# Tokens of a mixture of experts carried as DRAM rows instead of by selection products

**Profile.** One profiled execution on the slowest core, in us unless ns is written; L12 is line 12 of the kernel. 1 busy time (PEld: TensorE's weight loads), 2 busy tenths in 40 slices (PEclk: granted clock), 3 DMA queues, 4 the chain that ended last, 5 costly groups with the idle time before them and its releaser, 6 DMA issues.

```text
span 2120.9 us, 24636 instructions
## 1 busy us (share of the span) xinstructions
PE 1999.7 (94%) x9771; PEld 1616.1 (76%) x9771; DVE 1562.0 (74%) x1706; ACT 1298.4 (61%) x1541; POOL 25.4 (1%) x20
## 2 busy tenths in 40 slices
PE   5999999989989999899699999999999999999997
PEld 2666689977778888677587787878878787787875
DVE  6567578745655544566598998989989898998985
ACT  5366365545644443555376776867767676776864
POOL 1000000000000000000000000000000000000000
PEclk8999999999999999899799999999999999999999
DMA  9367445544245555243298998989989898998983
GB/s 336 126 230 266 160 158 193 185 159 139 103 171 183 180 190 186 99 154 125 80 331 335 356 375 304 377 318 361 371 309 373 323 358 326 354 370 307 373 325 116
DMA packets 249881, 534.68 MB, mean 252 GB/s; under 512 B 8306, under 2 KB 44146, under 8 KB 249632
## 3 DMA queue, kind: packets, MB, share of 16 engines
q1 hardware_dynamic: 248368, 528.91, 69.5%
q0 software_dynamic: 720, 2.88, 0.4%
q10 hardware_dynamic: 672, 1.25, 0.2%
HBM read 531.93 MB, written 1.06 MB: 251 GB/s over the span
## 4 chain that ended last, share of the span: by engine, by line
PE 82%; DVE 11%; ACT 4%; issue 2%; DMA 1%; ACTq 0%; SPq 0%; DVEq 0%
PE main L486 73%; DVE wlo L1555 5%; PE X L486 4%; PE Y L486 3%; ACT whi L1205 1%; PE Y L985 1%; DMA raw<-in_ada_w 1%; ACT xn L1236 1%; DVE al L1546 1%; PE X L985 0%; DVE work L1946 0%; DVE work L1829 0%; DVE work L1841 0%; DVE xn L1530 0%; DVE work L1843 0%
## 5 line engine op out<-in xcount | busy, mean ns | idle before, releaser
L1555 DVE TENSOR_TENSOR wlo<-raw,whi 128x1024 fp32r<-128x1024 f32 x994 | 1178.2, 1231 | 256.8 <-ACT whi L1205 249.0
L1205 ACT ACTIVATE whi<-raw 128x1024 fp32r<-128x1024 f32 x994 | 995.0, 1053 | 445.4 <-PE main L486 368.2
L486 PE MATMUL main<-whi,al 128*128 128x512 f32 x1504 | 599.8, 399 | 28.6 <-DVE al L1546 7.9
L486 PE MATMUL main<-whi,ah 128*128 128x512 f32 x1504 | 590.9, 393 | 0.0
L486 PE MATMUL main<-wlo,ah 128*128 128x512 f32 x1504 | 590.3, 392 | 0.0
L486 PEld LDWEIGHTS main<-whi,al 128*128 128x128 f32 x1504 | 285.8, 190 | 90.5 <-issue 33.5
L486 PEld LDWEIGHTS main<-whi,ah 128*128 128x128 f32 x1504 | 285.3, 190 | 61.2
L486 PEld LDWEIGHTS main<-wlo,ah 128*128 128x128 f32 x1504 | 286.2, 190 | 57.4
L486 PE MATMUL main<-whi,gl 128*128 128x512 f32 x560 | 223.6, 399 | 12.8 <-DVE wlo L1555 12.8
L486 PE MATMUL main<-whi,gh 128*128 128x512 f32 x560 | 221.3, 395 | 0.0
L486 PE MATMUL main<-wlo,gh 128*128 128x512 f32 x560 | 221.2, 395 | 0.0
(11 more groups left out here) (252 smaller groups left out, 1430.1 us busy)
## 6 DMA issues: line engine op xcount, KB each, us to landing
raw<-in_moe_w SPq DMA_DIRECT2D x338, 1024.0 KB, 6.0
raw<-in_dense_w SPq DMA_DIRECT2D x42, 1024.0 KB, 5.0
raw<-in_w_in SPq DMA_DIRECT2D x40, 1024.0 KB, 5.2
raw<-in_ada_w SPq DMA_DIRECT2D x24, 1024.0 KB, 7.1
raw<-in_w_up SPq DMA_DIRECT2D x22, 1024.0 KB, 5.2
raw<-in_w_down SPq DMA_DIRECT2D x11, 1024.0 KB, 4.9
raw<-in_w_o SPq DMA_DIRECT2D x8, 1024.0 KB, 5.3
raw<-in_ple_gate_w SPq DMA_DIRECT2D x8, 1024.0 KB, 5.4
```

Of the source, the lines that this page charges most:

```text
L486: ins = nc.tensor.matmul(out, lhsT, rhs, start=start, stop=stop)
L1205: fn(whi[:, s, half], raw[:, r, half], ACT.Copy).then_inc(sem, 1)
L1555: last = V.tensor_tensor(wlo[:, s, half], raw[:, r, half], whi[:, s, half].bitcast(F32), ALU.subtract)
```

**Starting point.**

| | before |
|---|---|
| median of 3 runs | 2120.51 us |
| the profiled execution, its span | 2122.64 us, 2120.9 us |
| TensorE matmuls (PE) busy | 1999.7 us, 94% |
| VectorE (DVE) busy | 1562.0 us, 74% |
| ScalarE (ACT) busy | 1298.4 us, 61% |
| GpSimd (POOL) busy | 25.4 us, 1% |
| DMA | 534.68 MB, mean 252 GB/s |
| loads of the experts' weights | 338 of 1024.0 KB, median 6.0 us to landing |
| granted TensorE clock, mean | 0.981 |

**Reference program.**

```python
def swiglu(x, w1, w3, w2):
    return (jax.nn.silu(x @ w1) * (x @ w3)) @ w2

def moe_swiglu(x, router_w, w1, w3, w2):
    xt = x.reshape(bsz * s_len, d)                 # 256 x 1024
    logits = (xt @ router_w).astype(jnp.float32)   # 256 x 8
    top_vals, top_idx = lax.top_k(logits, TOP_K)   # TOP_K = 2
    gates = jax.nn.softmax(top_vals, axis=-1)
    combine = jnp.sum(jax.nn.one_hot(top_idx, N_EXPERTS, dtype=jnp.float32)
                      * gates[..., None], axis=1).astype(x.dtype)
    out = jnp.zeros_like(xt)
    for e in range(N_EXPERTS):
        out = out + combine[:, e:e + 1] * swiglu(xt, w1[e], w3[e], w2[e])
    return out.reshape(bsz, s_len, d)
```

**Change tried.**

- Tokens to slots: GpSimd computes for each token and choice a row number, stores the normed tokens to DRAM, and writes each token's row to its two slots in a DRAM array with four indirect DMAs (rows of unused slots are zeroed beforehand). From the second expert on SyncE loads an expert's 128 rows, ahead of unit 20 of the expert before, and TensorE turns them with 8 transposes (`turn_rows`) instead of the selection product. The first expert still uses the product.
- Results back: each expert's output is stored as 128 DRAM rows, without weights. During the last expert GpSimd fetches every token's rows with indirect DMAs, and VectorE adds them to `h` with the token's two shares. The scatter product remains for the last expert alone.
- Gate and up units now hold 256 rows of 1024 columns (2 rows in each partition) and not 512 rows of 512, and serve two blocks at a time (`hidden` by pairs; the seventh block as before); two blocks are turned together.
- ScalarE and VectorE split units further ahead before they turn to a result, and the low part of the tokens is computed by VectorE.
- The second pass keeps the old way.

The diff, cut to its core:

```diff
+            def turn_rows():
+
+                for c in range(KD):
+                    last = tr(wide[0][:, c * P:(c + 1) * P], xn[:, 0, c * P:(c + 1) * P], ident)
+                last.then_inc(e_filled[X], 1)
+
...
-                def hidden(s, name, n):
-                    o = take(name, n)
-                    for kh in range(2):
-                        w = eunit(s + kh, 4, 512)
-                        for k in range(4):
-                            kk = 4 * kh + k
-                            last = mm3(o[:, :], (xh[:, kk, :], xl[:, kk, :]), cut(w, slice(None), k), kk == 0, kk == KD - 1)
+                def hidden(name, p):
+
+                    ns = range(2 * p, min(2 * p + 2, NF))
+                    kc = 8 // (2 * len(ns))
+                    os = [take(name, n) for n in ns]
+                    s = hidden_unit(2 * p, name)
+                    for q in range(KD // kc):
+                        w = eunit(s + q, kc, 512 * len(ns))
+                        for j, o in enumerate(os):
+                            for k in range(kc):
+                                kk = kc * q + k
+                                last = mm3(o[:, :], (xh[:, kk, :], xl[:, kk, :]),
+                                           cut(w, slice(None), k, slice(j * 512, (j + 1) * 512)), kk == 0, kk == KD - 1)
+                            if kk == KD - 1:
+                                full(last, name, ns[j])
                         free_units()
-                    full(last, name, n)
-
-                def turn(n):
-
-                    b, count = e_count(i, "up", n)
-                    pe.wait_ge(e_drained[b], count)
-                    o = take("turn", n)
-                    for c in range(4):
-                        last = tr(o[:, c * P:(c + 1) * P], hm[:, n % 2, c * P:(c + 1) * P], ident)
-                    full(last, "turn", n)
+
+                def turn(p):
+
+                    ns = range(2 * p, min(2 * p + 2, NF))
+                    for n in ns:
+                        b, count = e_count(it, odd, "up", n)
+                        pe.wait_ge(e_drained[b], count)
+                    o = take("turn", p)
+                    for n in ns:
+                        for c in range(4):
+                            at = 4 * (n % 2) + c
+                            last = tr(o[:, at * P:(at + 1) * P], hm[:, n % 2, c * P:(c + 1) * P], ident)
+                    full(last, "turn", p)
...
-                for n in range(NF):
-                    hidden(4 * n, "gate", n)
-                    if n == 0:
-
-                        pe.wait_ge(e_drained[2], i * E_USES[2] + 1)
-                        pe.wait_ge(e_drained[3], i * E_USES[3] + 1)
-                        for tt in range(TT):
-                            take("rows", tt)
-                            full(scatter(tt), "rows", tt)
-                        o = take("share")
-                        for tt in range(TT):
-                            last = tr(o[:, tt * P:(tt + 1) * P], pshare[:, tt, :], ident)
-                        full(last, "share")
+                for p in range(NP + 1):
+                    hidden("gate", p)
+                    if p == 0:
+                        if over:
+                            pe.wait_ge(e_drained[2], i * E_USES[2] + 1)
+                            pe.wait_ge(e_drained[3], i * E_USES[3] + 1)
+                            for tt in range(TT):
+                                take("rows", tt)
+                                full(scatter(tt), "rows", tt)
+                        if over or last_one:
+                            if last_one:
+                                pe.wait_ge(share_ready, 1)
+                            o = take("share")
+                            for tt in range(TT):
+                                last = tr(o[:, tt * P:(tt + 1) * P], pshare[:, tt, :], ident)
+                            full(last, "share")
                     else:
-                        turn(n - 1)
-                    hidden(4 * n + 2, "up", n)
+                        turn(p - 1)
+                    hidden("up", p)
...
-                    if t % 2 == 0:
-                        b, count = e_count(i, "turn", t // 2)
+                    if t % 4 == 0:
+                        b, count = e_count(it, odd, "turn", t // 4)
                         pe.wait_ge(e_drained[b], count)
                     if t == 1:
-                        turn(NF - 1)
-                    if t == 5:
-                        pe.wait_ge(e_pick, i + 2)
+                        turn(NP)
+                    if t == 5 and over:
+                        pe.wait_ge(e_pick, it * 2 + (odd - EXPERTS + 3))
                         take("gather")
                         gather()
-
+                    elif t == 5 and not last_one:
+                        pe.wait_ge(x_rows, 16 * (i + 1))
+                        take("gather")
+                        turn_rows()
...
-                if s < 4 * NF:
+                if s < 8 * NP:
+                    w = a["moe_w1_2" if s % 8 < 4 else "moe_w3_2"][0]
+                    src = w[e, (s % 4) * 256:(s % 4 + 1) * 256, (s // 8) * D:(s // 8 + 1) * D]
+                elif s < 4 * NF:
                     w = a["moe_w1_2" if s % 4 < 2 else "moe_w3_2"][0]
                     src = w[e, (s % 2) * 512:(s % 2 + 1) * 512, (s // 4) * 512:(s // 4 + 1) * 512]
                 else:
...
-                sp.dma_start(slot(n, 4, 512), expert_unit(0, s)).then_inc(raw_loaded[n % RAW], 16)
-
+                sp.dma_start(slot(n, 2, D), expert_unit(0, s)).then_inc(raw_loaded[n % RAW], 16)
+            def expert_rows(i):
+
+                if i == 1:
+                    sp.wait_ge(zeroed_rows, 32)
+                    sp.wait_ge(x_scattered, 16 * 5)
+                sp.wait_ge(e_filled[X], 1 if i == 1 else e_count((i - 2) // 2, i % 2, "gather")[1])
+                sp.dma_start(xn[:, 0, :], x_slots[i * P:(i + 1) * P, :]).then_inc(x_rows, 16)
...
+            def pair_units(it, over):
                 for pos in range(2, 2 * UE + 2):
-                    e = it * 2 + (pos // UE - first)
+                    e = it * 2 + pos // UE
                     if pos >= 2 * UE:
                         e = (it * 2 + 2) % EXPERTS
+                    elif not over and pos % UE == 20 and e < EXPERTS - 1:
+                        expert_rows(e + 1)
                     n = NU + pos
-                    sp.wait_ge(lo_ready, it * (2 * UE) + (NS + pos - RAW + 1))
...
+            def zero_rows(rows):
+                return bass.AP(tensor=a["zero_row"].tensor, offset=a["zero_row"].offset, ap=[[0, rows], [1, D]])
+
+            pool.wait_ge(*h_ready.after(2, TT - 1))
+            pool.dma_start(x_slots[P:EXPERTS * P, :], zero_rows((EXPERTS - 1) * P)).then_inc(zeroed_rows, 16)
+            pool.dma_start(y_slots[(EXPERTS - 1) * P:EXPERTS * P, :], zero_rows(P)).then_inc(zeroed_rows, 16)
...
+            pool.wait_ge(chosen_slots, 1)
+            then(G.tensor_tensor(wide_slot, slots8, base, ALU.add))
...
+            then(G.tensor_copy(y_from[:, :], moved_y))
+            pool.dma_start(xn_rows.rearrange("(t p) d -> p t d", p=P), xn[:, :, :]).then_inc(x_scattered, 16)
+            pool.wait_ge(zeroed_rows, 32)
+            for k in range(4):
+                G.indirect_dma_start(x_slots, bass.IndirectOffsetOnAxis(ap=x_to[:, k:k + 1], axis=0), xn[:, k % 2, :], None)\
+                    .then_inc(x_scattered, 16)
+            for i in range(EXPERTS - 1):
+                for n in range(2):
+                    b, count = e_count(i // 2, i % 2, "y", n)
+                    pool.wait_ge(e_drained[b], count)
+                pool.dma_start(y_slots[i * P:(i + 1) * P, :], yg).then_inc(y_stored, 16)
+            pool.wait_ge(y_stored, 16 * (EXPERTS - 1))
+            pool.wait_ge(e_filled[X], e_count(3, 0, "gather")[1])
+            for w in range(2):
+                if w:
+                    pool.wait_ge(y_added, 2)
+                for tt in range(TT):
+                    k = TT * w + tt
+                    G.indirect_dma_start(xn[:, tt, :], None, y_slots, bass.IndirectOffsetOnAxis(ap=y_from[:, k:k + 1], axis=0))\
+                        .then_inc(y_rows, 16)
...
-                def turned_h(n, c):
-                    o, _ = e_result("turn", n, c)
-                    fn(eh[:, 4 * n:4 * n + 4, :], o[:, 0:512].rearrange("p (c t) -> p c t", c=4), ACT.Copy).then_inc(e_hi, 1)
+                def turned_h(p, c):
+                    o, _ = e_result("turn", p, c)
+                    n = min(8, KF - 8 * p)
+                    fn(eh[:, 8 * p:8 * p + n, :], o[:, 0:n * P].rearrange("p (c t) -> p c t", c=n), ACT.Copy).then_inc(e_hi, 1)
                 for n in range(NF):
-                    o, free = e_result("gate", n, 4 * n + 2)
+                    c = hidden_unit(n, "up") + 1
+                    o, free = e_result("gate", n, c)
+                    if n > 1:
+                        b, count = e_count(it, odd, "up", n - 2)
```

(276 more changed lines are left out.)

47 lines of the change are left out of this document (30 added, 17 removed).

**After the run.** New time over old: 0.9855, so faster.

The changed kernel takes 2089.69 us (median of 4 runs, 2088.08 to 2090.88) against 2121.28 us before (4 runs): a ratio of 0.9855, with a 95% interval from 0.9839 to 0.987. That is 31.6 us less, in the forecast direction and inside the range, 2.3 us from its slow end, but some 20 us short of the 2069 us predicted.

A forecast was written before the change was run, and what follows sets the result against it. TensorE was taken to bound the experts, with transfers becoming the limit after the change; 121.3 us per expert, between 119.9 and 122.9, saves 6.4 us each, 51 us over eight: 2069 us, range 2052 to 2092 us.

The forecast's parts named there:

- TensorE's sum: Per expert on TensorE: scatter 2 x 1.72 us, gather to transposes 2.71 us, split wait 1.6 us removed; 127.71 to 119.9 us.
- The third term: In each expert, splitting further ahead may take away TensorE's wait of 1.6 us for a split.
- The transfers as the new limit: Per expert, 45.1 MB with rows at 367 GB/s takes 122.9 us, longer than TensorE's 119.9 us, so transfers become the limit.
- 121.3 us, called the middle: Time taken per expert, 6.4 us less than 127.71; 4 KB gate and up rows may lift the transfer rate a little.
- The fetches "beside the last expert": Fetches of output rows run beside the last expert, which counts among the eight experts giving 51 us.
- the forecast gain: Each expert takes 6.4 us less than 127.71 us; eight experts give 51 us.
- No wait for the scattered rows: SyncE wants the scattered rows only at unit 20, some 45 us into the first expert; no wait expected there.
- The slower way: Row traffic holds mixed transfers to 345 GB/s: 130.7 us per expert, about 2145 us; slower was given a chance of 0.06.

**Why the prediction was right in direction and 20 us short.**

The main cause of the gain is TensorE's time: the scatter products (3.44 us per expert) and the gather product (3.59 us, now 0.87 us of transposes) stood on the path of a kernel that TensorE bounds. With products of that size put back on TensorE, and rows, pairs and splits left as changed, the kernel took 2123.27 us, 1.0008 of before (0.9996 to 1.0019). On balance nothing else in the change made it faster. The main cause of the shortfall is that the transfers run full beside the shorter TensorE work: with half of the bytes of the experts' weights left out, and all work of the engines kept, the kernel took 2071.37 us instead of 2089.69 us, and a middle expert 121.3 us instead of 123.25 us.

- **TensorE's sum: two of three terms right.** The prediction took the scatter (3.44 us), the difference between gather and row turn (2.71 us) and a wait of 1.6 us off the 127.71 us of an expert, to 119.9 us. With half of the weights' bytes left out an expert took 121.3 us, which is 127.71 less the two products, 6.15 us, within 0.3 us. The third term failed: the wait for a split after the tokens' stage, which splitting further ahead was to remove, is still there (8.6 us in six experts with half of the weights' bytes, 1.4 us each). In the trace ScalarE rounds no unit until VectorE has scaled the new tokens, and VectorE then puts the tokens' low part (1.14 us) between two units.
- **The transfers as the new limit: right, and then talked away.** The prediction had 45.1 MB per expert, rows included, and at 367 GB/s this gave 122.9 us; the six middle experts took 123.25 us, at 366 GB/s and a share of 0.98. The step that failed was taking 121.3 us, called the middle between the two figures (it is 121.4), because weight rows of 4 KB instead of 2 KB might lift the rate. That an expert also took 121.3 us with half of the weights' bytes is chance. With the gate and up units cut in 2 KB rows again the kernel took 2089.44 us at the same 366 GB/s. This is worth 6 x 1.95 = 11.7 us of the 20. The Trainium skill's page "DMA: Bandwidth & Descriptors" (Specifications) gives line rate for transfers of 512 B and more; the pair of runs agrees, as 2 KB and 4 KB do not differ. The reason behind my 122.9 us was too simple, though: with 112 of 128 rows of each expert's loads and stores and the fetches left out, the middle experts still took 122.4 us, at 361 GB/s and a share of 0.97. The weights alone almost fill the transfers. What the rows add is not settled: the middle experts took 121.9 us when only those rows were left out, and 122.5 to 123.3 us in three runs that moved all of them.
- **The fetches "beside the last expert": the last expert gave nothing.** The prediction gave all eight experts 6.4 us and the fetches no cost. The last expert took 160.8 us from its rows' turn to the scatter, 0.9 us more than before. With the four fetches left out it took 153.3 us, which is the forecast gain, and the kernel 2078.31 us, 11.4 us less. VectorE's adds of the fetched rows stayed in that run, so the adds alone do not explain the loss. Part of the 7.5 us is TensorE's clock. TensorE stood for 3.3 us before the turn of two blocks at 1994.04 (2.0 us without the fetches), while VectorE did two adds between two products that TensorE waited for, and its granted clock fell to 0.5 of full speed (1.2 GHz) until about 1999.6: the turn took 1.94 us instead of 0.87, and a matmul came every 0.43 us instead of every 0.23. The weight load of 10 us on the chain is no cause: loads of up to 11 us stand on the chain of the middle experts too. Lines of the chain (start us, us, what), then the two windows (ends, us, busy us of PE, PEld, DVE, ACT and POOL, granted clock, DMA share, GB/s):

```profile
1963.78 2.39 DVE h L2116 x2
...
1976.80 10.08 DMA raw<-in_moe_w
...
1994.04 1.94 PE Y L1038 x8
```

```profile
1986.00:1996.00 10.00, 5.63 (x24) 4.36 (x23) 9.66 (x10) 4.22 (x5) 0.00 (x0) 0.84 0.93 360
1996.00:2006.00 10.00, 10.00 (x37) 7.96 (x37) 7.44 (x8) 7.42 (x8) 0.00 (x0) 0.81 0.65 217
```

Over the last expert TensorE was busy 147.3 us here and 143.7 us without the fetches, with the same matmuls, and the remaining 3.9 us of the difference are idle time. The clock fell for a while in the last expert of other runs too, one of them without fetches, so the fall is not the fetches' alone. With 112 of 128 rows of the loads and stores left out and the fetches kept, the clock stayed at 1.00 and the last expert took 155.1 us; with the fetches left out as well it took 154.6 us. What the fetches by themselves cost is therefore open.

- **No wait for the scattered rows: right.** GpSimd issued the last scattering DMA at 1053.17 us, and SyncE came to the load of the second expert's rows at 1092.44 us, 53 us after the first gather; its loads of weights went on 1.8 us later.
- **The slower way did not come.** In it the row traffic held the transfers down to 345 GB/s, for 130.7 us per expert and about 2145 us; they ran at 366 GB/s.

In sum: forecast 8 x 6.4 = 51 us, and measured in the stretch of the experts 5.8 us in the first, 6 x 4.46 us in the middle ones and -0.9 us in the last, 31.7 us. The first figure is in part luck of one execution: the first expert took 107.2 us there, and 109.1 to 109.4 us in the five other runs in which the products were not put back. Left open is how the lost time divides between the weights themselves and the rows. Cutting the loads and stores of rows, or the fetches, or both, shortened the stretch by 11.9, 9.9 and 9.2 us, and the six middle experts, with the same code, differed by 4.4 us between two executions.

**What to carry to other kernels.**

When one engine bounds a stage and another resource is within a few per cent of full there, compute the stage's time for both after the change and take the larger one, not a middle: here 119.9 and 122.9 us, and 123.25 us came. Work "in the background" of a stage whose transfers are full can have a price: leaving out 2.1 MB of fetches took 11.4 us off the kernel, where their bytes at the stage's rate come to 5.7 us, and in the trace part of it was TensorE's clock after a stop. To learn which limit holds a stage, relieve one at a time without touching the order: putting TensorE's work back and halving the bytes settled here what the shares of 0.94 to 0.98 could not.

**What the runs showed of the hardware.**

The rate of full transfers is not one number: over the six middle experts it was 366 GB/s at a share of 0.98, and in single stretches of 10 us of the last expert, at shares of 0.97 to 1.04, between 348 and 409 GB/s. The highest came for 20 us while the rows were fetched by indirect DMA beside the weights; but with the fetches and most of the rows left out the same place showed 403 and 401 GB/s, so it is not the fetches' doing. The Trainium skill's page "DMA: Bandwidth & Descriptors" (Specifications) puts the limit of HBM for one core at about 358 GB/s, half of what it gives for a stack; the kernel ran on one core, which went past that figure, and the measurement decides.

Seven of the eight indirect DMAs of 128 rows held GpSimd for 0.94 to 1.16 us each, but the last of the four fetches held it for 6.71 us (1967.69), and so it did in every other run that had the fetches. The scattering ones landed after 6.0 us, the fetching ones after 8.3 us (medians). The 29 small operations on GpSimd that compute the row numbers took 10 us from the first to the last (1037.66 to 1047.61), beside the first gather.
